# Two weight sums of a seven-product feed-forward in a tile of their own, and an earlier place for the first iteration's operand differences

## The chip, the cores and the metric

The kernel runs on one core of a Trainium2 chip. The core has a matrix engine (PE, which the profile shows as matmuls, PE, and weight loads, PEld), a vector engine (DVE), a scalar engine (ACT), a general engine (POOL) and a queue that issues most DMAs (SP). Each engine works through its own list of instructions in order; they wait for each other by semaphores alone. The metric is the device time of one launch in microseconds (us), lower is better.

## The reference, cut to what matters

One layer of a hybrid decoder: three branches, an output projection, and a gated feed-forward. The change touches the feed-forward alone, with the hidden width 2816 and the model width 1024, on 1032 token columns (1024 of a prompt, 8 of samples):

```
h = x + z @ p['w_o']
f = rmsnorm(h, p['norm_ffn'])
return h + (jax.nn.silu(f @ p['w_ffn_gate']) * (f @ p['w_ffn_up'])) @ p['w_ffn_down']
```

All is float32 to the outside. The kernel writes each operand as a high and a low part (`_hi`, `_lo`: a rounded copy, and the rest) and adds three products, hi x hi, hi x lo, lo x hi.

## The kernel before, in words

The feed-forward is the last stage, in the function `tail`. The hidden width is cut into 11 groups of 256 (`FFG`), 128 rows of hidden units twice (j = 0, 1). Group 0 is computed plainly: `first_pairs` runs four units (gate and up of j = 0, then of j = 1, `unit(0)` to `unit(3)`), then `down(0)` multiplies back and adds to the residual `h` in 16 output steps q of nine matmuls each.

Groups 1 to 10 are the iterations, each of two pairs (an even n and an odd n = 2i-2, 2i-1) and a `down(i)`. A pair makes gate and up of 128 hidden units by a scheme in which eight half-size products become seven (Winograd's form of Strassen's). With the four weight blocks A11, A12, A21, A22 it needs the sums S1 = A21 + A22, S2 = S1 - A11, S3 = A11 - A21 and S4 = A12 - S2 as weights. On the operand side it needs differences of the token halves, made once in the first iteration: `differences(q)` for q = 0 to 3 on DVE, each of four instructions that use `minus_b12(q)` of ACT, then split by `vt_high` (ACT) and `vt_low` (DVE), the last one by `vl_high` and `vl_low`.

A weight chunk is 128 x 512 values; an iteration has 18 (7 + 7 + 4). Each is split by ACT's `w_high` and then POOL's `w_low` into a ring of four places (chunk c uses c % 4), and a place is free when PE has done the product four chunks before (`slot_free`). In pair n chunk c = `first_of(n)` + r serves product r: r = 0, 1, 6 come straight from the loaded weights (`raw`), r = 2 is S2, 3 is S1, 4 is S3, 5 is S4. Before the change the four sums lie in `fw_sum`, also by c % 4, so each is made when its place of the ring is free: on DVE by `sums(n, r)` (S2 by two instructions, S4 by three from the four blocks, S3 and S1 by one), except that S2 of the even pair is made on POOL by `sums_s2`.

The order around it is written out by hand in one list for each engine (`pair`, `down`, and the lists of the first iteration). PE's `product(n, r)` waits for its weights (`flo`), for its bank of PSUM and for copies: `copy_p1`, `copy_u2` and `copy_p5` are ACT's copies of products 1, 3 and 4 (r = 0, 2, 3) into `tmp`, which PE needs before product r = 2, 4 and 5, since it goes on adding in those banks. DVE evicts the other sums into the gate halves (`g_a`, `g_b`) and up halves (`u_a`, `u_b`), scales them (`scale_a` and others), ACT takes the sigmoid (`sigma_a`, `sigma_b`), POOL multiplies (`weigh_a`, `weigh_b`), and ACT and POOL split the result for `down` (`a_high`, `a_low`). In the first iteration the same work of group 0 is `gate_one`, `sigma_one`, `weigh_one`, `up_one`, `a_high_one`, `a_low_one`; `root` (ACT's square root) and DVE's two reciprocals make the norm's factor from PE's row sums.

`tmp` has five places of 1032 columns: before, gate halves and up halves of the even pair lie in places 1 and 2, of the odd pair in 3 and 4. SP loads the next half of a pair's weights over the first (`w_load`) when the first two or three chunks are split and S4 is made (`s_done`).

Lines that the profile names: 2382, 2388 and 2394 are `copy_p1`, `copy_u2` and `copy_p5`; 2366 `w_high`; 2513 `w_low`; 2555 `a_low`; 2542 and 2544 `weigh_a`; 2880 the first eviction of a pair and 2897 the last; 2873 `scale_a`; 2859 to 2868 `sums` (2866 to 2868 are S4); 2702 PE's products; 2754 PE's `down`; 2664 PE's units; 2674 PE's row sums; 2826 and 2832 the first and last instruction of `differences`; 2836 `vt_low`; 2842 `gate_one`; 2847 `up_one`; 2342 `minus_b12`; 2356 `root`; 2532 the second half of `weigh_one`.

Of the kernel before, what the change touches and what calls it, by code (L numbers as in the profile page):

```python
# [11 lines left out]
ALU = mybir.AluOpType  # L12
# [2027 lines left out]
def tail(nc, d, per, up):  # L2040
# [12 lines left out]
    with ExitStack() as ctx:  # L2053
# [17 lines left out]
        s_done, ps_done, fhi, flo, p_mm, pev_a, pev_d, d_mm, d_two, d_ev = (  # L2071
            sem(x) for x in ("s_done", "ps_done", "fhi", "flo", "p_mm", "pev_a", "pev_d", "d_mm", "d_two", "d_ev"))
# [38 lines left out]
        fw_sum = w_sum[:].rearrange("p s (x k) m -> p (s x) k m", x=2)  # L2111

# [84 lines left out]
        def by_pool(n, r):  # L2197

            return n % 2 == 0 and r == 2

        def summed(eng, c):

            what, i, n, r = kind(c)
            if what != "pair" or r not in (2, 3, 4, 5):
                return False
            if by_pool(n, r):
                eng.wait_ge(ps_done, n // 2 + 1)
            else:
                eng.wait_ge(s_done, sums_no(n, r))
            return True  # L2210

        def sums_no(n, r):

            return 7 * (n // 2) + (r - 2 if n % 2 == 0 else r + 2)
# [4 lines left out]
        def _(sp):  # L2219
            clear_last(sp)  # L2220

            def w_load(u):
# [3 lines left out]
                elif u >= U_F + 2:  # L2226
# [3 lines left out]
                    else:  # L2230
# [56 lines left out]
        def _(act):  # L2287
# [117 lines left out]
            def a_high(n):  # L2405
# [5 lines left out]
                act.activation(a_hi[j], tmp[:, 2 + 2 * j], ACT.Copy).then_inc(ahi_done, 1)  # L2411
# [41 lines left out]
            vt_high(0)  # L2453
            root(0)
# [663 lines left out]
```

## Time and profile before

| what | value |
|---|---|
| three runs | 2521.06, 2524.44, 2527.05 us, median 2524.44 |
| the profiled execution | 2530.14 us, its span from first to last instruction 2528.4 us |
| PE, PEld busy | 2331.3 us (92%), 2140.7 us (85%) |
| DVE, ACT, POOL busy | 1365.4 us (54%), 802.8 us (32%), 794.1 us (31%) |
| mean granted clock of TensorE | 0.953 of full speed |
| HBM | 176.80 MB read, 55.08 MB written |

The feed-forward's units begin at 1801 us of the span and its first products at 1878 us; the rest of the span is ten iterations of two pairs and a `down`. A line of a timeline gives the start and the length of an instruction in us, its engine and line, output and inputs, and in brackets how long the engine had idled and what released it. "x3" is three alike in a row. Wait views give the sum, the count and the longest.

### The profile page before, as it was taken

The page shows a single profiled execution, that of the slowest core. Times are in us where ns is not written, and L with a number is a line of the kernel's source. Part 1 is how long each engine was busy: PE and PEld are TensorE (multiplying, and loading weights), DVE is VectorE, ACT ScalarE, POOL GpSimd, SP SyncE. Part 2 cuts the span into 40 slices and gives each one's busy share as a digit, 9 for nine tenths or more (in the row PEclk, how much of TensorE's full clock was granted, in tenths as well). Part 3 has the DMA queues.
Part 4 walks back from the last instruction along what each step waited for, and adds up shares of the span by engine and source line. Part 5 has one row for each costly group of instructions (what it writes and reads, how often), then busy time and mean ns, then how long its engine had stood idle before and what let it go on. Part 6 is the DMA issues. An engine that isn't in the chain of part 4 may idle for free. (4 is left out here: it accounts for less than half of the span.)

```text
span 2528.4 us, 39112 instructions
## 1 busy us (share of the span) xinstructions
PE 2331.3 (92%) x14855; PEld 2140.7 (85%) x14855; DVE 1365.4 (54%) x2419; ACT 802.8 (32%) x1531; POOL 794.1 (31%) x563
## 2 busy tenths in 40 slices
PE   7998878889999989989985989999999999999999
PEld 7997547778889778889974756799999999999999
DVE  6476012525436375465544321484577777777777
ACT  5222011233243454464434200342322222222222
POOL 2212101112211111010004122034566666666665
PEclk9998689999999989999977999999999999999999
DMA  5324516125424131121007344442211111111112
GB/s 175 107 99 135 158 38 187 57 59 192 144 57 133 53 99 49 41 75 37 30 7 210 84 138 146 160 176 92 67 42 47 46 50 44 49 51 51 51 51 101
DMA packets 135433, 226.96 MB, mean 90 GB/s; under 512 B 30842, under 2 KB 93178, under 8 KB 134652
## 3 DMA queue, kind: packets, MB, share of 16 engines
q1 hardware_dynamic: 117596, 190.98, 24.6%
q0 software_dynamic: 5664, 21.79, 2.5%
q10 hardware_dynamic: 12000, 11.80, 1.6%
q8 instruction: 119, 1.95, 0.3%
q14 instruction: 54, 0.44, 0.1%
HBM read 176.80 MB, written 55.08 MB: 92 GB/s over the span
## 5 line engine op out<-in xcount | busy, mean ns | idle before, releaser
L1129 PE MATMUL att_facc<-h_hi,att_w_hi 128*128 128x344 f32 x960 | 338.6, 353 | 59.3 <-DVE att_zf L1309 46.1
L1129 PE MATMUL att_facc<-h_lo,att_w_hi 128*128 128x344 f32 x960 | 315.9, 329 | 0.0
L1129 PE MATMUL att_facc<-h_hi,att_w_lo 128*128 128x344 f32 x960 | 315.5, 329 | 0.0
L1024 POOL TENSOR_TENSOR att_w_lo<-att_raw,att_w_hi 128x1024 fp32r<-128x1024 f32 x40 | 98.0, 2451 | 562.7 <-ACT att_w_hi L1162 562.7
L1167 ACT ACTIVATE att_pr<-att_S,att_nmx 128x63 f32<-128x63 f32 (+8 forms) x192 | 110.0, 573 | 472.1 <-DVE att_nmx L1328 471.8
L1129 PEld LDWEIGHTS att_facc<-h_hi,att_w_hi 128*128 128x128 f32 x960 | 188.9, 197 | 73.9 <-DVE att_zf L1309 43.7
L1309 DVE TENSOR_TENSOR att_zf<-att_facc,h_rstd 128x344 f32<-128x344 f32 x120 | 61.8, 515 | 295.3 <-PE att_facc L1129 294.8
L1129 PEld LDWEIGHTS att_facc<-h_lo,att_w_hi 128*128 128x128 f32 x960 | 188.9, 197 | 8.1 <-issue 7.7
L1129 PEld LDWEIGHTS att_facc<-h_hi,att_w_lo 128*128 128x128 f32 x960 | 188.5, 196 | 0.0
L2513 POOL TENSOR_TENSOR up_w_lo<-up_raw,up_w_hi 128x512 fp32r<-128x512 f32 x112 | 157.4, 1415 | 83.7 <-ACT up_w_hi L2366 83.7
L2905 DVE TENSOR_TENSOR up_z<-tl_bank,up_z 128x688 f32<-128x688 f32 x176 | 153.9, 875 | 27.5 <-PE tl_bank L2754 8.4
L2513 POOL TENSOR_TENSOR up_w_lo<-up_w_sum,up_w_hi 128x512 fp32r<-128x512 f32 x80 | 112.3, 1409 | 71.0 <-ACT up_w_hi L2366 71.0
L2702 PE MATMUL tl_bank<-up_x_hi,up_w_lo 128*128 128x258 f32 x640 | 129.0, 283 | 0.0
L2702 PE MATMUL tl_bank<-up_x_lo,up_w_hi 128*128 128x258 f32 x640 | 128.9, 283 | 0.0
L2702 PE MATMUL tl_bank<-up_x_hi,up_w_hi 128*128 128x258 f32 x640 | 128.6, 282 | 0.0
L1092 PE MATMUL att_tp<-per_ident,att_pr 128*128 128x128 f32 x592 | 105.5, 291 | 15.8 <-DVE att_pr L1337 15.8
L1179 ACT ACTIVATE att_ptr<-att_tp 63x128 f32<-63x128 f32 (+4 forms) x256 | 98.3, 410 | 68.4 <-PE att_tp L1092 67.9
L2366 ACT ACTIVATE up_w_hi<-up_raw 128x512 fp32r<-128x512 f32 x112 | 67.7, 624 | 132.0 <-PE tl_bank L2754 66.0
L1328 DVE TENSOR_REDUCE att_nmx<-att_S 128x1 f32<-128x63 f32 (+8 forms) x192 | 104.9, 547 | 6.6
L2702 PE MATMUL tl_bank<-tl_x_hi,up_w_hi 128*128 128x258 f32 x480 | 97.6, 285 | 11.7 <-POOL up_w_lo L2513 11.7
L282 POOL TENSOR_TENSOR fr_w_lo<-fr_raw,fr_w_hi 128x1024 fp32r<-128x1024 f32 x22 | 53.9, 2454 | 173.0 <-ACT fr_w_hi L301 173.0
L2754 PE MATMUL tl_bank<-tl_x_hi,up_w_hi 128*128 128x344 f32 x480 | 101.5, 319 | 0.0
(447 smaller groups left out, 5902.6 us busy)
## 6 DMA issues: line engine op xcount, KB each, us to landing
up_raw<-in_w_ff SPq DMA_DIRECT2D x66, 512.0 KB, 3.6
z<-att_zf SPq DMA_DIRECT2D x120, 172.0 KB, 3.9
att_raw<-in_w_in SPq DMA_DIRECT2D x40, 512.0 KB, 4.1
tl_tmp<-z SPq DMA_DIRECT2D x24, 516.0 KB, 6.2
fr_raw<-in_w_in SPq DMA_DIRECT2D x14, 512.0 KB, 5.6
zn<-fr_x SPq DMA_DIRECT2D x10, 516.0 KB, 2.9
fr_x<-in_xT SPq DMA_DIRECT2D x8, 644.0 KB, 9.5
up_raw<-in_w_up ACTq DMA_DIRECT2D x10, 512.0 KB, 3.8
```

Source lines behind the costliest of these rows:

```text
L1024: pool.tensor_tensor(w_lo[:, u % 2], raw[:, u % 2], w_hi[:, u % 2].bitcast(F32), ALU.subtract).then_inc(f_lo, 1)
L1092: mm = pe.transpose(tp[tg % 2][:, (t % 4) * P:(t % 4 + 1) * P], pr[:, J % 2, t * P:(t + 1) * P], per["ident"][:])
L1129: mm = pe.matmul(facc[:, 0:CW], w[:, u % 2, k, :], h[:, k, c * CW:(c + 1) * CW], start=(x == 0), stop=(x == 23))
L1167: act.activation(pr[:, J % 2, 0:n], S[J % 2][:, 0:n], ACT.Exp, bias=nmx[:, J % 2:J % 2 + 1], accum_out=rs[:, J % 2:J % 2 + 1]).then_inc(s_ ...
L1179: act.activation(ptr[0:w, vg % 4, 0:m], tp[tg % 2][0:w, 0:m], ACT.Copy).then_inc(s_te, 1)
L1309: dve.tensor_tensor(zf[:, g % 4], facc[:, 0:CW], per["rstd"][:, c * CW:(c + 1) * CW], ALU.mult).then_inc(f_ev, 1)
L1328: dve.tensor_reduce(nmx[:, J % 2:J % 2 + 1], x[:, 0:n], AX, ALU.max, negate=True).then_inc(s_max, 1)
L2366: act.activation(fw_hi[:, c % 4], w_source(c), ACT.Copy).then_inc(fhi, 1)
L2513: pool.tensor_tensor(fw_lo[:, c % 4], w_source(c), fw_hi[:, c % 4].bitcast(F32), ALU.subtract).then_inc(flo, 1)
L2702: mm = pe.matmul(a[:, b], wt[:, c % 4, p, :], part_of(*xv, p, v)[:, b * CH:(b + 1) * CH], start=r in (0, 1, 3) and p == 0 and x == 0, stop ...
L2754: mm = pe.matmul(acc[q % 2][:, b, 0:CW], wt[:, c % 4, m % 4, :], xa[:, b * CW:(b + 1) * CW], start=x == 0, stop=x == 2)
L2905: dve.tensor_tensor(chunks(h[:, m])[:, 0:2], acc[q % 2][:, 0:2, 0:CW], chunks(h[:, m])[:, 0:2], ALU.add).then_inc(d_two, 1)
```

## The change

S1 and S2 get places in `tmp[:, 1]`, outside of the ring. They are made together, S1 = A21 + A22 and S2 = S1 - A11, by `sums_two`, on POOL for the even pair and on DVE for the odd one; S4 = A12 - S2 becomes one instruction (`sum_s4`), placed on DVE with S3 (`sum_s3`) ahead of the pair's first eviction. The gate halves of both pairs now share `tmp[:, 2]`, the up halves lie in places 3 and 4, and some waits change accordingly. ACT and POOL split four chunks of the next even pair during `down` where it was three, and the order of `copy_u2`, `sigma_a` and `weigh_a` among the splits changes. In the first iteration `differences(1)` and `differences(2)`, `minus_b12(1)` to `minus_b12(3)` and a few splits move forward in the lists of DVE, ACT and POOL.

```diff
+        s1, s2 = (tmp[:, 1, x * HT:x * HT + 4 * P].rearrange("p (k m) -> p k m", k=4) for x in range(2))
...
-            t = tmp[:, 1 + 2 * (n % 2)], tmp[:, 2 + 2 * (n % 2)]
+            t = tmp[:, 2], tmp[:, 3 + n % 2]
...
-                return fw_sum[:, c % 4]
+                return s2 if r == 2 else s1 if r == 3 else fw_sum[:, c % 4]
...
+        def sums_ready(eng, n):
+            if n % 2 == 0:
                 eng.wait_ge(ps_done, n // 2 + 1)
             else:
-                eng.wait_ge(s_done, sums_no(n, r))
+                eng.wait_ge(ds_done, n // 2 + 1)
...
-                                sp.wait_ge(flo, first_of(n) + 3)
+                                sp.wait_ge(flo, first_of(n) + 2)
                                 sp.wait_ge(s_done, sums_no(n, 5))
...
             def w_high(c):
-                if not summed(act, c):
+                what, i, n, r = kind(c)
+                if what == "pair" and r in (4, 5):
+                    act.wait_ge(s_done, sums_no(n, r))
+                else:
                     slot_free(act, c)
-                    raw_in(act, c, False)
+                    if what == "pair" and r in (2, 3):
+                        sums_ready(act, n)
+                    else:
+                        raw_in(act, c, False)
...
             def copy_p1(n):
                 act.wait_ge(p_mm, NPR * n + 1)
-                if n >= 2:
-                    act.wait_ge(pev_d, 4 * n - 4)
+                if n:
+                    act.wait_ge(pev_d, 4 * n)
...
             def copy_u2(n):
-                if n >= 2:
-                    act.wait_ge(ub_done, n - 1)
+                if n:
+                    act.wait_ge(ub_done, n)
...
             def pair(n):          # ACT
                 if n % 2 == 0:
                     copy_p1(n)
-                    w_high(c + 3)
                 w_high(c + 4)
+                w_high(c + 5)
+                copy_u2(n)
                 sigma_a(n)
-                copy_u2(n)
-                w_high(c + 5)
                 w_high(c + 6)
                 copy_p5(n)
...
             vt_high(0)            # ACT, first iteration
+            minus_b12(1)
             root(0)
             w_high(4)
             root(1)
             w_high(5)
-            minus_b12(1)
+            vt_high(1)
             sigma_one(0)
-            vt_high(1)
             w_high(6)
             w_high(7)
+            minus_b12(2)
+            w_high(8)
+            vt_high(2)
             a_high_one(0)
-            minus_b12(2)
-            vt_high(2)
-            w_high(8)
+            minus_b12(3)
+            w_high(9)
             sigma_one(1)
-            w_high(9)
-            minus_b12(3)
...
-            def sums_s2(n):       # POOL
+            def sums_two(n):
-                slot_free(pool, c)
-                raw_in(pool, c, True)
+                raw_in(pool, first_of(n), True)
+                if n:
+                    pool.wait_ge(s_done, sums_no(n - 1, 5))
                 pchains[0] += 1
-                pool.tensor_tensor(to, block_of(1, 0), block_of(1, 1), ALU.add).then_inc(pch, 1)
+                pool.tensor_tensor(s1, block_of(1, 0), block_of(1, 1), ALU.add).then_inc(pch, 1)
                 pool.wait_ge(pch, pchains[0])
-                pool.tensor_tensor(to, to, block_of(0, 0), ALU.subtract).then_inc(ps_done, 1)
+                pool.tensor_tensor(s2, s1, block_of(0, 0), ALU.subtract).then_inc(ps_done, 1)
...
             def pair(n):          # POOL
-                if n % 2 == 0:
-                    w_low(c + 3)
                 w_low(c + 4)
-                weigh_a(n)
                 w_low(c + 5)
                 w_low(c + 6)
+                weigh_a(n)
                 w_low(c + 7)
...
-                for c in range(3):
-                    if c == 2:
-                        sums_s2(2 * i)
+                for c in range(4):
                     w_low(NC0 + NC * i + c)
+                    if c == 0:
+                        sums_two(2 * i)
...
+            def sums_two(n):      # DVE
+                raw_in(dve, first_of(n), True)
+                dve.wait_ge(flo, first_of(n - 1) + 4)
+                chain(dve.tensor_tensor(s1, block_of(1, 0), block_of(1, 1), ALU.add))
+                dve.tensor_tensor(s2, s1, block_of(0, 0), ALU.subtract).then_inc(ds_done, 1)
+
+            def sum_s3(n):
+                c = first_of(n) + 4
                 slot_free(dve, c)
                 raw_in(dve, c, True)
...
-                else:
-                    chain(dve.tensor_tensor(to, a12, a22, ALU.subtract))
-                    chain(dve.tensor_tensor(to, to, a11, ALU.add))
-                    dve.tensor_tensor(to, to, a21, ALU.subtract).then_inc(s_done, 1)
+                dve.tensor_tensor(fw_sum[:, c % 4], block_of(0, 0), block_of(1, 0), ALU.subtract).then_inc(s_done, 1)
+
+            def sum_s4(n):
+                c = first_of(n) + 5
+                slot_free(dve, c)
+                sums_ready(dve, n)
+                dve.tensor_tensor(fw_sum[:, c % 4], block_of(0, 1), s2, ALU.subtract).then_inc(s_done, 1)
...
             def pair(n):          # DVE
-                sums(n, 4)
+                sum_s3(n)
+                sum_s4(n)
                 dve.wait_ge(p_mm, NPR * n + 2)
                 dve.wait_ge(pev_a, 3 * n + 1)
                 dve.tensor_tensor(halves(g_a), acc_of(n, 1), halves(g_a), ALU.add).then_inc(pev_d, 1)
                 scale_a(n)
-                sums(n, 5)
...
                 if n % 2 == 0:
-                    sums(n + 1, 2)
+                    sums_two(n + 1)
...
-                if n % 2 == 0:
-                    sums(n + 1, 3)
...
-                sums(2 * i, 3)    # DVE, end of down(i)
...
             vt_low(0)             # DVE, first iteration
+            differences(1)
             dve.wait_ge(rt_done, 1)
...
             gate_one(0)
-            differences(1)
             vt_low(1)
+            differences(2)
             up_one(0)
-            differences(2)
             vt_low(2)
             gate_one(1)
             differences(3)
```

POOL's list of the first iteration changes in the same way: `w_low(8)` goes ahead of `a_low_one(0)`, `w_low(9)` ahead of `weigh_one(1)`, and `sums_two(0)` behind `w_low(NC0)`.

## Rows read from the trace of the kernel before

**Rows 1.** Waits of PE from 1400 us on: us in total, times, longest.
```profile
PE tl_bank L2702 <- POOL up_w_lo L2513: 11.7, 10, 1.2
```

**Rows 2.** Timeline of PE around the odd pair's sixth product, second iteration of pairs.
```profile
2042.00 0.41 PE L2702 MATMUL tl_bank<-up_x_hi,up_w_lo 128*128 128x258 f32 x2
2043.56 0.48 PE L2702 MATMUL tl_bank<-tl_x_hi,up_w_hi 128*128 128x258 f32 x2 [1.16 <-POOL up_w_lo L2513]
```

**Rows 3.** Timeline of PE, the first two output steps of `down(0)`.
```profile
1849.06 0.63 PE L2754 MATMUL tl_bank<-up_x_lo,up_w_hi 128*128 128x344 f32 x3
1849.53 0.63 PE L2754 MATMUL tl_bank<-up_x_hi,up_w_lo 128*128 128x344 f32 x3
...
1855.85 1.23 PE L2754 MATMUL tl_bank<-up_x_hi,up_w_hi 128*128 128x344 f32 x3 [5.69 <-DVE tl_tmp L2847]
...
1859.21 0.63 PE L2754 MATMUL tl_bank<-up_x_lo,up_w_hi 128*128 128x344 f32 x3
```

**Rows 4.** Busy us by engine (count) in a stretch; third from last: PEclk.
```profile
1855.80:1857.00 1.20, 1.15 (x4) 1.16 (x5) 1.20 (x2) 1.06 (x1) 0.03 (x1) 0.50 0.14 41
```

**Rows 5.** Timeline of DVE, end of an even pair and start of the odd one.
```profile
2028.58 0.69 DVE L2897 TENSOR_TENSOR tl_tmp<-tl_bank,tl_tmp 128x516 f32<-128x516 f32 x1
...
2033.78 0.70 DVE L2880 TENSOR_TENSOR tl_tmp<-tl_bank,tl_tmp 128x516 f32<-128x516 f32 x1 [1.70 <-PE tl_bank L2702]
2034.51 1.80 DVE L2873 TENSOR_TENSOR tl_tmp<-tl_tmp 128x516 f32<-128x516 f32 x1
2036.23 1.77 DVE L2866 TENSOR_TENSOR up_w_sum<-up_raw 128x512 f32<-128x512 f32 x1
...
2039.73 1.67 DVE L2868 TENSOR_TENSOR up_w_sum<-up_w_sum,up_raw 128x512 f32<-128x512 f32 x1
```

**Rows 6.** Timeline of POOL in the same odd pair.
```profile
2033.33 2.42 POOL L2555 TENSOR_TENSOR tl_x_lo<-tl_tmp,tl_x_hi 128x1032 fp32r<-128x1032 f32 x1
...
2042.15 1.27 POOL L2513 TENSOR_TENSOR up_w_lo<-up_w_sum,up_w_hi 128x512 fp32r<-128x512 f32 x1 [1.29 <-ACT up_w_hi L2366]
```

**Rows 7.** Timeline of ACT in the same odd pair.
```profile
2030.88 0.60 ACT L2382 ACTIVATE tl_tmp<-tl_bank 128x516 f32<-128x516 f32 x1 [1.55 <-PE tl_bank L2702]
...
2041.44 0.63 ACT L2366 ACTIVATE up_w_hi<-up_w_sum 128x512 fp32r<-128x512 f32 x1 [3.97 <-DVE up_w_sum L2868]
...
2042.50 0.58 ACT L2394 ACTIVATE tl_tmp<-tl_bank 128x516 f32<-128x516 f32 x1
```

**Rows 8.** One line's instructions: ns min/median/max, first and last start.
```profile
L2867 DVE TENSOR_TENSOR up_w_sum<-up_w_sum,up_raw x20: 692/1178/1671, 1887.1 to 2489.8; 128x512 f32<-128x512 f32 x20
```

**Rows 9.** DMA issues of the page: KB each, median us from issue to landing.
```profile
up_raw<-in_w_ff SPq DMA_DIRECT2D x66, 512.0 KB, 3.6
```

**Rows 10.** Single lines of DVE in the first iteration, as in rows 8.
```profile
L2826 DVE SCALAR_TENSOR_TENSOR tl_tmp<-up_z,tl_nvec,tl_tmp x4: 747/2168/2905, 1738.2 to 1846.6; 128x516 f32<-128x516 f32 x4
...
L2842 DVE TENSOR_TENSOR tl_tmp<-tl_bank,tl_tmp x2: 1226/1230/1233, 1818.9 to 1843.1; 128x1032 f32<-128x1032 f32 x2
...
L2847 DVE TENSOR_TENSOR tl_tmp<-tl_bank,tl_tmp x2: 1219/1222/1225, 1831.3 to 1854.6; 128x1032 f32<-128x1032 f32 x2
```

**Rows 11.** Timeline of POOL: second half of `weigh_one(1)`.
```profile
1848.02 2.73 POOL L2532 TENSOR_TENSOR tl_tmp<-tl_tmp 128x1032 f32<-128x1032 f32 x1
```

**Rows 12.** Timeline of ACT around `root(0)` and `minus_b12(1)`.
```profile
1808.04 1.28 ACT L2356 ACT_TABLE_LOAD   x1
1811.37 0.83 ACT L2356 ACTIVATE tl_tmp<-tl_bank,per_eps 128x688 f32<-128x688 f32 x1 [2.04 <-PE tl_bank L2674]
...
1815.75 0.72 ACT L2342 ACTIVATE tl_tmp<-up_z,tl_nvec 128x516 f32<-128x516 f32 x1
```

**Rows 13.** Timeline of DVE: `vt_low(0)`.
```profile
1808.06 3.18 DVE L2836 TENSOR_TENSOR up_x_lo<-tl_tmp,up_x_hi 128x2064 fp32r<-128x2064 f32 x1 [2.52 <-ACT up_x_hi L2346]
```

**Rows 14.** Timeline of PE: the last row sums before `unit(1)`.
```profile
1814.00 0.74 PE L2674 MATMUL tl_bank<-tl_tmp,per_ones 128*128 128x344 f32 x2
1814.32 0.90 PE L2664 MATMUL tl_bank<-tl_x_hi,up_w_hi 128*128 128x344 f32 x3
```

More of the change, by code:

```diff
@@ L2193, in w_source @@
                     return block_of(0 if r < 2 else 1, 0 if r == 0 else 1)
-                return fw_sum[:, c % 4]
+                return s2 if r == 2 else s1 if r == 3 else fw_sum[:, c % 4]
             return raw[:, x % 2, 4 * r:4 * r + 4]
[L2197 to L2206, printed above, removed]
+        def sums_ready(eng, n):
+            if n % 2 == 0:
                 eng.wait_ge(ps_done, n // 2 + 1)
             else:
-                eng.wait_ge(s_done, sums_no(n, r))
-            return True
+                eng.wait_ge(ds_done, n // 2 + 1)
         def sums_no(n, r):
-            return 7 * (n // 2) + (r - 2 if n % 2 == 0 else r + 2)
+            return 2 * n + r - 3
         block = ctx.enter_context(nc.Block())
@@ L2392, in copy_p5 @@
                 if n >= 2:
-                    act.wait_ge(alo_done, 2 + n - 1)
+                    act.wait_ge(alo_done, n + 1)
                 act.activation(halves(gate_up(n)[3]), acc_of(n, 3), ACT.Copy).then_inc(pev_a, 1)
@@ L2397, in sigma_a @@
                 act.wait_ge(ga_done, n + 1)
-                act.wait_ge(alo_done, 2 + n - 1)
+                if n == 0:
+                    act.wait_ge(vl_lo, 1)
+                elif n >= 2:
+                    act.wait_ge(alo_done, n + 1)
                 act.activation(gate_up(n)[2], gate_up(n)[0], ACT.Sigmoid).then_inc(sga, 1)
@@ L2410, in a_high @@
                     act.wait_ge(d_mm, 16 * (i - 1) + 8 * (j + 1))
-                act.activation(a_hi[j], tmp[:, 2 + 2 * j], ACT.Copy).then_inc(ahi_done, 1)
+                act.activation(a_hi[j], tmp[:, 3 + j], ACT.Copy).then_inc(ahi_done, 1)
             def pair(n):
@@ L2476, in _ @@
             w_high(NC0 + 2)
+            w_high(NC0 + 3)
             vl_high(1)
@@ L2596, in _ @@
             w_low(7)
+            w_low(8)
             a_low_one(0)
-            w_low(8)
+            w_low(9)
             weigh_one(1)
-            w_low(9)
             w_low(10)
@@ L2604, in _ @@
             w_low(NC0)
+            sums_two(0)
             vl_low(0)
             w_low(NC0 + 1)
-            sums_s2(0)
             w_low(NC0 + 2)
+            w_low(NC0 + 3)
             vl_low(1)
@@ L2612, in _ @@
                 pair(2 * i - 1)
-                for c in range(3):
-                    if c == 2:
-                        sums_s2(2 * i)
+                for c in range(4):
                     w_low(NC0 + NC * i + c)
+                    if c == 0:
+                        sums_two(2 * i)
         @block.tensor
@@ L2847, in up_one @@
                 dve.tensor_tensor(chunks(g), acc[1][:, :, 0:CW], chunks(g), ALU.mult).then_inc(gu_ev, 1)
-            def sums(n, r):
-                if n >= 2 * (FFG - 1):
-                    return
-                c = first_of(n) + r
-                to = fw_sum[:, c % 4]
-                a11, a12, a21, a22 = (block_of(x, y) for x in range(2) for y in range(2))
+            def sums_two(n):
[5 more added lines that the diff above has]
+                c = first_of(n) + 4
                 slot_free(dve, c)
                 raw_in(dve, c, True)
-                if r == 2:
-                    chain(dve.tensor_tensor(to, a21, a22, ALU.add))
-                    dve.tensor_tensor(to, to, a11, ALU.subtract).then_inc(s_done, 1)
-                elif r == 3:
-                    dve.tensor_tensor(to, a21, a22, ALU.add).then_inc(s_done, 1)
-                elif r == 4:
-                    dve.tensor_tensor(to, a11, a21, ALU.subtract).then_inc(s_done, 1)
-                else:
-                    chain(dve.tensor_tensor(to, a12, a22, ALU.subtract))
-                    chain(dve.tensor_tensor(to, to, a11, ALU.add))
-                    dve.tensor_tensor(to, to, a21, ALU.subtract).then_inc(s_done, 1)
+                dve.tensor_tensor(fw_sum[:, c % 4], block_of(0, 0), block_of(1, 0), ALU.subtract).then_inc(s_done, 1)
[4 more added lines that the diff above has]
+                dve.tensor_tensor(fw_sum[:, c % 4], block_of(0, 1), s2, ALU.subtract).then_inc(s_done, 1)
             def scale_a(n):
```

8 lines of the change are left out of this document (3 added, 5 removed).

## The prediction

> **What bounds the kernel now.** Read the share of busy time by engine first: TensorE (PE) is busy nearly all through the feed-forward, so the last 650 us are its instruction stream plus the places where it stands still. The view of who waited for whom, cut to PE and that stretch, then shows what can be won at all. Its longest entry is ten waits of 1.2 us, one per iteration, released by POOL's `w_low` [rows 1]. The reader should next see in PE's timeline where the gap lies: between the fifth and the sixth product of the odd pair, with nothing missing elsewhere in the iteration [rows 2]. The start-to-start loss is larger than the idle figure, because the ends of matmuls overlap: the two matmuls at 2042.00 follow each other by 0.12, so the next was due at 2042.24 and came at 2043.56, 1.32 us late; the first two after it took 0.48 instead of 0.41. I count 1.39 us an iteration, 13.9 us over ten.
>
> The second stall is single: in `down(0)` PE ran its first output group at 1848.6 to 1850.0 and stood until 1855.85 for DVE's `up_one(1)` [rows 3]. Due at 1850.00, late by 5.85. Behind it four groups of three matmuls took from 1855.85 to 1859.21, 3.36 us where 0.47 each (1.88, the distance of the two groups before the stall) is normal: PE had stood for 5.7 us, and the granted clock there is 0.50, that is the 1.2 GHz level [rows 4]. That is 1.47 more, 7.3 in all. Nothing in the tail offers more than these 13.9 + 7.3 = 21.2 us.
>
> **The change, part by part. The ten gaps.** Walk back from the gap in an odd pair. PE waited for POOL (2042.15, 1.27), which waited for ACT's `w_high` of S4 (2041.44, 0.63), which waited for DVE's third S4 instruction, 2039.73 to 2041.40 [rows 5, 6, 7]. Before it DVE did the eviction at 2033.78, `scale_a` for 1.80, then three S4 instructions of 1.77, 1.67 and 1.67, in a row. Each costs 0.69 alone and 1.67 when POOL reads SBUF beside it: the same line shows both [rows 8]. The reader sees the mechanism in the times: `scale_a` ends 0.55 after POOL's 2.42 us `a_low` (2033.33 to 2035.75) has ended. A DVE instruction with two SBUF inputs waits for the POOL instruction in flight, and POOL then for it.
>
> The change takes two of the three S4 instructions out (S4 = A12 - S2, S2 kept in a tile), and puts the one left before the eviction. Over an iteration DVE does six such instructions fewer (twelve to six); POOL keeps its count, and ACT also. Products follow each other by 2.90 us (ACT sees the odd pair's first end at 2030.88, DVE the second at 2033.78 [rows 5, 7]). Without the gap I place the odd pair's events so:
> - S4 starts at 2033.78, but `a_low` holds POOL until 2035.75, so it ends at 2036.3 (before: 2041.4). The eviction follows to 2037.0, `scale_a`, blocked once by `w_low`, to 2038.1.
> - ACT: `w_high` of S4 2036.35 to 2037.0, then `copy_u2` at the third product's end (2036.7) to 2037.6, `sigma_a` at 2038.15, `w_high(c+6)`, then `copy_p5` at the fourth product's end, 2039.6 to 2040.2 (before 2042.50 [rows 7]).
> - POOL: `w_low` of S3 2036.3 to 2037.55, of S4 2038.1 to 2039.35, of c+6 to 2040.7, `weigh_a` to 2043.3.
> PE wants S3 and `copy_u2` for the fifth product at 2039.6: both there 2.0 us ahead. It wants S4 and `copy_p5` for the sixth at 2042.4: there 3.0 and 2.2 ahead. c+6 for the seventh at 2045.3 is 4.6 ahead. So the whole gap goes, 13.9 us; less only if S4 and what follows is held by two more POOL instructions than I count.
>
> What hides the rest. S1 and S2 of the odd pair take the place of the S2 pair of instructions on DVE behind the even pair's last products, with equal counts. S3 stays at its product's end. The tile `tmp[:, 2]` now serves both pairs, so `copy_p1` of the odd pair waits for the even pair's last eviction: that ends at 2028.58 + 0.69 = 2029.3, and `copy_p1` starts at 2030.88 for another reason [rows 5, 7]; 1.6 us of cover, and the product behind it starts at 2033.6, so it must slip 3.6 us before PE notices. Behind `copy_p1` ACT holds `w_high` of S1, `a_high`, S3 and S4. `weigh_a` moves behind two `w_low` on POOL (2.6 us); its user is the last eviction, which in the odd pair starts at 2049 by my walk, against 2043.3. SP loads the next weights after S4 as before, now 4 to 5 us sooner, 3.6 us to landing [rows 9]; an earlier load into a free buffer costs nothing. During `down` POOL makes S1 and S2 one chunk earlier, where it stands idle, and S1's split falls at `down`'s end, 8.7 us before the fourth product.
>
> **The first iteration.** `differences(1)` goes before the reciprocals and `differences(2)` before `up_one(0)`; `minus_b12(3)` goes before `sigma_one(1)`. What this pays: before, `differences(3)` could start only at 1846.6 and pushed `up_one(1)` to 1854.6, though PE's operands for it ended at 1848.6 [rows 3, 10]. Now `differences(3)` finds its ACT input done and starts right behind `gate_one(1)`, which I place between 1841.5 and the 1843.1 of before [rows 10]. It ends at 1842.7 to 1844.4; four difference instructions take 0.75 each alone and up to 2.9 behind POOL's long ones [rows 10]; `weigh_one(1)` ended at 1850.75 and moves with `gate_one(1)` to 1849.4 or later [rows 11]. Taking two of the four as blocked, `up_one(1)` runs 1850.0 to 1851.2. Floor: unit 3 seen ended at 1849.15, plus 1.23, is 1850.4. Ceiling: nothing gained by `gate_one` and all four blocked as before, 8.0 us, 1844.4 + 8.0 + 1.2 = 1853.6. Stall at the second group 0.9 (0.1 to 3.3), and at this length the ten gaps, whose restart row shows 0.48 for 0.41, let me expect no 1.2 GHz stretch.
>
> What it costs: ACT now does `minus_b12(1)` before `root(0)`, waiting for DVE's `vt_low(0)` to end at 1811.24 [rows 12, 13]; 0.72 puts it at 1812.0. Only then comes the table load for the square root, 1.28 us, which now has nothing to hide it; before it ran at 1808.04 in a wait [rows 12]. No row shows a load followed at once by its user. From below it costs 1.28; from above the 3.33 between the load's start and its user's, 1808.04 to 1811.37. I take 1.28, the duration itself. Then `root(0)`, 0.83, ends at 1814.1 (ceiling 1816.2), and PE, which wants it at 1814.00 for the row sums [rows 14], stands 0.3 us (ceiling 2.4).
>
> The Trainium skill, "ScalarE: Activation LUTs", section "What ACT_TABLE_LOAD costs", says that a switch costs the load of about 1283 ns, which the trace shows to the digit, and a drain of about 1380 ns behind it, which no row here can show, since both loads stand in waits. By that page `root(0)` would end at 1815.5, and PE would stand some 1.6 us instead of 0.3: an estimate that would take 1.3 us off the gain.
>
> `differences(1)` takes 3 us before the reciprocals, which so start at 1815.0 instead of at `root(0)`'s end, 1812.2 [rows 12], and `gate_one(0)` comes at 1821.7 instead of 1818.9; PE's unit 2 needs it at 1825.9 (three units of 11.4 lie between 1814.3 and 1848.6 [rows 3, 14]), covered. `up_one(0)` behind `differences(2)` comes at 1834.8 instead of 1831.3 [rows 10]; it ends at 1836.0, unit 3 needs it at 1837.5. That cover is the thin one, 1.5 us; two more blocked instructions would cost 0.5 us of PE.
>
> Sum here: 7.3 before, 0.3 + 0.9 + 0.1 for a restart after: 6.0 us gained (0 to 7.2).
>
> **Sum.** 13.9 + 6.0 = 19.9 us. The profiled execution took 2530.1 (span 2528.4, 1.7 around it), so 2510.2 by its own time. It lies 5.7 above the median of the three runs, 2524.4; the gaps are counts of the same instructions in each run, so I take the same 19.9 from the median: 2504.5, -0.8%.
>
> **Rivals.**
> - *First stage gains nothing*: `up_one(1)` comes as late by another way, POOL's `weigh_one` and blocked differences, or the exposed table load eats it. For: two thin covers there and a chain through three engines. Against: `minus_b12(3)` was the wait that ended last. 2524.4 - 13.9 = 2510.5.
> - *Half the gaps stay*: S4 waits behind `a_low` and another POOL instruction or two, and `copy_u2`, queued behind S4's `w_high` on ACT, comes late for the fifth product. Each blocked turn is 1.75; the cover 2.0; two more leave 1.5 us a pair, as much as now. 2524.4 - 6 = 2518.5.
> - *Slower*: the shared `tmp[:, 2]`. DVE's S1 and S2 for the odd pair stand ahead of the even pair's last eviction and wait for the odd pair's weights; `copy_p1` waits for that eviction and PE's third product for `copy_p1`. It decides from 2032.9 on (now 2029.3). Landing 6 us later than it does would cost 2.5 us in each of ten iterations, 25, against 20 gained: 2529.5. Against: that load waits for the split of c+6, which my walk has earlier, and landed in time.
> - *It doesn't do what it says*: the gap has two releasers, S4's split and `copy_p5`; if `copy_p5` were late by itself the gap would stay. But it stood behind S4 on ACT [rows 7]. 2524.
>
> **Chances.** Forecast 0.72, first stage nothing 0.13, half the gaps 0.08, slower 0.04, nothing 0.03. The range 2500 to 2516 holds the first two whole: below, all 21.2 us and 3 us of scatter between runs; above, 13.9 less a few. Faster by over 0.2% (5 us, what a measurement of this kernel can tell): the first two and most of the third, 0.90; within, 0.06; slower 0.04.
>
> **What would show it.** In the after trace no PE wait on `w_low` in the odd pairs, iterations 1.4 us shorter, S4 ending about 5 us earlier than before, one DVE line for it at 0.7 or 1.7 and not three. At `down(0)` a stall near 1 us for `up_one(1)` and none of the 0.50 clock; a short stall before the row sums at 1814 for `root(0)`. It is wrong if PE shows a new wait on `copy_p1`, on `copy_u2` or on `up_one(0)`, or if `down(0)` still ends at 1878.

## The result, and the profile after

| | before | after | difference |
|---|---|---|---|
| median of 4 runs each, us | 2523.32 (2521.06 to 2527.05) | 2500.91 (2498.64 to 2501.83) | -22.4 |
| ratio, 95% | | 0.9909 (0.9894 to 0.9924) | |
| span of the profiled execution, us | 2528.4 | 2498.3 | -30.1 |
| instructions | 39112 | 39073 | -39 |
| DVE busy us (instructions) | 1365.4 (2419) | 1287.7 (2359) | -77.7 (-60) |

The 60 instructions that DVE lost are the six in each of ten iterations. The two spans differ by more than the medians, so the span is cut at marks that both kernels have, into a stage A (the first iteration) and a stage B (the ten others). PE's timeline gives them: the first matmul of `unit(0)` (L2664) and the first of the first product (L2702).

| kernel | `unit(0)` starts | first product | stage A, between them | stage B, from there to the end | A + B |
|---|---|---|---|---|---|
| before | 1801.5 | 1878.6 | 77.1 | 649.8 | 726.9 |
| after | 1791.2 | 1862.6 | 71.4 | 635.7 | 707.1 |

The feed-forward is 19.8 us shorter: 5.7 in its first iteration and 14.1 in the ten others. The other 10.3 us of the spans lie ahead of `unit(0)`, in code that the change does not touch.

Who waited for whom on PE from 1780 us on (total, times, longest) has one line left beside [rows 1], whose ten waits are gone:

```profile
PE tl_bank L2754 <- DVE tl_tmp L2847: 1.1, 1, 1.1
```

That one wait in PE's timeline, the first output steps of `down(0)`, against [rows 3]:

```profile
1839.50 0.63 PE L2754 MATMUL tl_bank<-up_x_hi,up_w_lo 128*128 128x344 f32 x3
1841.24 0.74 PE L2754 MATMUL tl_bank<-up_x_hi,up_w_hi 128*128 128x344 f32 x3 [1.10 <-DVE tl_tmp L2847]
1841.82 0.63 PE L2754 MATMUL tl_bank<-up_x_lo,up_w_hi 128*128 128x344 f32 x3
```

The group due at 1839.97 came at 1841.24, 1.27 late, and the next one 0.58 after it instead of 0.47: 1.38 us lost, against 7.3 before. Busy time by engine in two stretches, behind that wait and over one iteration and more of pairs (third from last: the granted clock), against [rows 4]:

```profile
1841.20:1844.00 2.80, 2.76 (x17) 2.77 (x18) 2.23 (x4) 1.07 (x1) 2.80 (x2) 1.00 0.23 47
1990.00:2190.00 200.00, 200.00 (x1531) 200.00 (x1530) 122.33 (x167) 59.41 (x97) 128.61 (x89) 1.00 0.17 51
```

PE is busy for all of the 200 us, at a clock of 1.00. The odd pair of the second iteration, DVE's timeline, against [rows 5]:

```profile
2009.81 0.69 DVE L2895 TENSOR_TENSOR tl_tmp<-tl_bank,tl_tmp 128x516 f32<-128x516 f32 x1
...
2015.01 2.51 DVE L2866 TENSOR_TENSOR up_w_sum<-up_raw,tl_tmp 128x512 f32<-128x512 f32 x1 [2.16 <-PE tl_bank L2702]
2017.44 0.68 DVE L2879 TENSOR_TENSOR tl_tmp<-tl_bank,tl_tmp 128x516 f32<-128x516 f32 x1
```

L2866 is S4, one instruction now, and L2879 the eviction, with `scale_a` behind it. POOL in the same pair, against [rows 6]: `a_low`, then the two splits of S3 and S4 in one row.

```profile
2014.56 2.41 POOL L2556 TENSOR_TENSOR tl_x_lo<-tl_tmp,tl_x_hi 128x1032 fp32r<-128x1032 f32 x1
2016.93 3.46 POOL L2515 TENSOR_TENSOR up_w_lo<-up_w_sum,up_w_hi 128x512 fp32r<-128x512 f32 x2
```

S4 ends 0.55 us behind the end of `a_low`: 2014.56 + 2.41 + 0.55 = 2017.52. ACT, against [rows 7]: `copy_p1`, S4's `w_high`, `copy_u2`, `copy_p5`.

```profile
2012.11 0.60 ACT L2381 ACTIVATE tl_tmp<-tl_bank 128x516 f32<-128x516 f32 x1 [1.50 <-PE tl_bank L2702]
...
2017.55 0.63 ACT L2365 ACTIVATE up_w_hi<-up_w_sum 128x512 fp32r<-128x512 f32 x1 [2.85 <-DVE up_w_sum L2866]
2018.09 0.58 ACT L2387 ACTIVATE tl_tmp<-tl_bank 128x516 f32<-128x516 f32 x1
...
2020.78 0.60 ACT L2393 ACTIVATE tl_tmp<-tl_bank 128x516 f32<-128x516 f32 x1 [0.36 <-PE tl_bank L2702]
```

`copy_p5` now waits for PE's product and not for S4. The first iteration on DVE (`gate_one(0)`, `up_one(0)`, `gate_one(1)`, two of `differences(3)`, `up_one(1)`), against [rows 10]:

```profile
1811.32 1.23 DVE L2842 TENSOR_TENSOR tl_tmp<-tl_bank,tl_tmp 128x1032 f32<-128x1032 f32 x1
...
1825.11 1.22 DVE L2847 TENSOR_TENSOR tl_tmp<-tl_bank,tl_tmp 128x1032 f32<-128x1032 f32 x1
...
1831.83 1.23 DVE L2842 TENSOR_TENSOR tl_tmp<-tl_bank,tl_tmp 128x1032 f32<-128x1032 f32 x1 [2.33 <-POOL up_x_lo L2537]
...
1834.31 2.91 DVE L2831 SCALAR_TENSOR_TENSOR tl_tmp<-up_z,per_vec,tl_tmp 128x516 f32<-128x516 f32 x1
1837.25 2.79 DVE L2832 SCALAR_TENSOR_TENSOR tl_tmp<-up_z,per_vec,tl_tmp 128x516 f32<-128x516 f32 x1
1839.96 1.22 DVE L2847 TENSOR_TENSOR tl_tmp<-tl_bank,tl_tmp 128x1032 f32<-128x1032 f32 x1
```

POOL's second half of `weigh_one(1)`, against [rows 11], is what the last difference waited behind:

```profile
1836.74 2.75 POOL L2533 TENSOR_TENSOR tl_tmp<-tl_tmp 128x1032 f32<-128x1032 f32 x1
```

ACT from `minus_b12(1)`, which waits for `vt_low(0)` (L2836), to `root(0)`, against [rows 12, 13], and PE at the row sums that need it, against [rows 14]:

```profile
1800.96 0.73 ACT L2335 ACTIVATE tl_tmp<-up_z,tl_nvec 128x516 f32<-128x516 f32 x1 [3.25 <-DVE up_x_lo L2836]
1801.70 1.28 ACT L2349 ACT_TABLE_LOAD   x1
1803.00 0.83 ACT L2349 ACTIVATE tl_tmp<-tl_bank,per_eps 128x688 f32<-128x688 f32 x1
```

```profile
1803.22 0.64 PE L2664 MATMUL tl_bank<-tl_x_hi,up_w_lo 128*128 128x344 f32 x3
1803.88 0.85 PE L2674 MATMUL tl_bank<-tl_tmp,per_ones 128*128 128x344 f32 x2
1804.31 0.90 PE L2664 MATMUL tl_bank<-tl_x_hi,up_w_hi 128*128 128x344 f32 x3
```

The row sums were due at 1803.69 (three matmuls, 0.47) and came at 1803.88, and the step behind them is 0.43 instead of 0.32: 0.3 us. The weights' transfers of [rows 9] stand at the same 3.6 us.

### The profile page after: what moved, and what is told of

The parts are those of the page before. It is cut to its first block and busy times, and to the rows that moved or that the text cites. A ratio compares the mean times of both kernels' runs of the same rounds, so it can differ in the third digit from the quotient of the medians.

```text
span 2498.3 us, 39073 instructions
## 1 busy us (share of the span) xinstructions
PE 2321.0 (93%) x14855; PEld 2132.4 (85%) x14855; DVE 1287.7 (52%) x2359; ACT 805.1 (32%) x1531; POOL 786.0 (31%) x563
## 5 line engine op out<-in xcount | busy, mean ns | idle before, releaser
L2702 PE MATMUL tl_bank<-up_x_hi,up_w_lo 128*128 128x258 f32 x640 | 129.0, 283 | 0.0
L2702 PE MATMUL tl_bank<-up_x_lo,up_w_hi 128*128 128x258 f32 x640 | 129.0, 283 | 0.0
L2702 PE MATMUL tl_bank<-up_x_hi,up_w_hi 128*128 128x258 f32 x640 | 128.5, 282 | 0.0
L2754 PE MATMUL tl_bank<-tl_x_hi,up_w_lo 128*128 128x344 f32 x480 | 101.3, 319 | 0.0
L2754 PE MATMUL tl_bank<-tl_x_lo,up_w_hi 128*128 128x344 f32 x480 | 101.3, 319 | 0.0
```

The lines of the kernel that those rows point to most:

```text
L2702: mm = pe.matmul(a[:, b], wt[:, c % 4, p, :], part_of(*xv, p, v)[:, b * CH:(b + 1) * CH], start=r in (0, 1, 3) and p == 0 and x == 0, stop ...
L2754: mm = pe.matmul(acc[q % 2][:, b, 0:CW], wt[:, c % 4, m % 4, :], xa[:, b * CW:(b + 1) * CW], start=x == 0, stop=x == 2)
```

## Experiments

Single times scatter by several us, so each experiment is read by the same marks; its median and ratio stand beside them. The expectations give the marks of before and after as 77.0 and 650.0, 71.4 and 635.9, read from weight loads; the table has the matmuls, up to 0.2 apart.

| run | median us (runs) | ratio to before, 95% | `unit(0)` starts | A | B | A + B |
|---|---|---|---|---|---|---|
| first iteration alone | 2521.40 (12) | 0.9979 (0.9966 to 0.9992) | 1791.3 | 71.4 | 649.5 | 720.9 |
| tile alone | 2512.16 (8) | 0.9951 (0.9935 to 0.9968) | 1790.6 | 77.9 | 635.7 | 713.6 |
| `minus_b12(3)` alone | 2517.73 (1) | - | 1792.4 | 73.9 | 649.6 | 723.5 |
| after, again | 2507.29 (6) | 0.9932 (0.9912 to 0.9951) | 1793.4 | 71.4 | 635.7 | 707.1 |
| S4 in three | 2513.93 (4) | 0.9958 (0.9932 to 0.9985) | 1797.1 | 71.4 | 643.0 | 714.4 |
| S4 late | 2504.56 (2) | 0.9922 (0.9893 to 0.9951) | 1794.9 | 71.4 | 637.8 | 709.1 |
| S4 in three, late | 2516.66 (1) | - | 1791.0 | 71.4 | 652.5 | 723.9 |
| pad of one | 2514.24 (5) | 0.9958 (0.9932 to 0.9983) | 1798.6 | 71.4 | 644.5 | 715.8 |
| pad of two | 2549.34 (2) | 1.0099 (1.0070 to 1.0128) | 1792.6 | 71.4 | 683.5 | 754.9 |
| early load | 2501.58 (1) | - | 1793.0 | 71.1 | 635.7 | 706.8 |
| early load, `up_one(1)` early | 2502.51 (4) | 0.9907 (0.9890 to 0.9923) | 1794.4 | 71.9 | 635.7 | 707.6 |

**Two parts, or one?** The kernel before with only the new order of its first iteration (ACT, POOL and DVE lists as in the change, the pairs as before):

```diff
+            minus_b12(1)
             root(0)
...
+            differences(1)
             dve.wait_ge(rt_done, 1)
...
+            differences(2)
             up_one(0)
-            differences(2)
```

> The kernel before with the changed order of the first iteration alone (ACT, DVE and POOL lists), the weight sums as before. Marks: from the first matmul of unit(0) to the first product (77.0 us before, 71.4 after the whole change), and from there to the end of the span (650.0 before, 635.9 after). Theory, the change is two separate gains: first mark 71.4, second 650.0, so 5.6 us faster than before (2517.7 against 2523.3), and the ten waits of 1.2 us for the split of S4 all still there. Rival, the gain in the median is more than the two stages show (22.4 us against 19.7) because something ahead of the feed-forward became faster too: then this kernel or the one with the tile alone gains some 3 us more than its marks.

The kernel after with the old order of the first iteration:

```diff
-            minus_b12(1)
             root(0)
...
+            minus_b12(1)
             sigma_one(0)
...
-            differences(2)
             up_one(0)
+            differences(2)
```

> The changed kernel with the first iteration's order of before: only the weight sums with their tile and what goes with them. Theory: first mark 77.0 (the 5.7 us wait of down(0) and the stretch at half clock are back), second 635.9, so 14.1 us faster than before (2509.2 against 2523.3). Rival, the parts need each other: the second mark above 637 or the first not 77.

The first has A of after and B of before, the second B of after and A of before (0.8 longer, see the last section): the parts add. By the times too: 0.9979 x 0.9951 = 0.9930, and the kernel after in the same series 0.9932 (0.9912 to 0.9951).

> The changed kernel once more. Theory, the gain is 19.7 us, what the two stages show, and the rest of the 22.4 between the medians is scatter of what runs ahead of the feed-forward: marks 71.4 and 635.9 to 0.3, the start of unit(0) elsewhere by some us (1801.4 and 1791.0 in the two profiles), and a difference to before between 17 and 23. Rival, the change also shortens what runs ahead: unit(0) starts near 1791 again and the difference is 22 or more.

The repeat gives the same A and B to 0.1 us, while its median is 6.4 above that of the first series. Its first product is at 1864.8, and over all profiles here `unit(0)` starts between 1790.6 and 1801.5; the profile of before is the latest of them. The first iteration alone runs the same code as before ahead of `unit(0)` and starts it 10.2 us sooner. The difference builds up in several stages of PE, 2.6 us by the first matmul of L681 at 242 us and 6.9 by that of L1642 at 1374, so the change does not account for it.

**One instruction of the new order.** The kernel before with one line moved:

```diff
+            minus_b12(3)
             sigma_one(1)
             w_high(9)
-            minus_b12(3)
```

> The kernel before with one move: ACT does minus_b12(3) ahead of sigma_one(1) and not behind w_high(9). Theory, that input was the wait that ended last for differences(3): it starts right behind gate_one(1), 2.2 us sooner, and the wait of down(0) for up_one(1) falls from 5.7 to about 3 us; if that is too short for a drop of the granted clock, the first mark falls from 77.0 to 73 to 73.5, else to 74.3. Rival, the DVE order and the differences blocked beside POOL decide: up_one(1) comes within 1 us of its old place, first mark 76 or more.

A is 3.2 us shorter, a little over half of the 5.7: this input was the wait that ended last. The other moves bring the remaining 2.5; they were not run one by one. Only 1.2 of it is waiting (2.3 against 1.1). PE's timeline of this run behind the wait shows what else the wait cost:

```profile
1843.34 0.74 PE L2754 MATMUL tl_bank<-up_x_hi,up_w_hi 128*128 128x344 f32 x3 [2.32 <-DVE tl_tmp L2847]
1843.91 0.64 PE L2754 MATMUL tl_bank<-up_x_lo,up_w_hi 128*128 128x344 f32 x3
1844.38 0.78 PE L2754 MATMUL tl_bank<-up_x_hi,up_w_lo 128*128 128x344 f32 x3
1844.96 1.06 PE L2754 MATMUL tl_bank<-up_x_hi,up_w_hi 128*128 128x344 f32 x3
1845.82 1.06 PE L2754 MATMUL tl_bank<-up_x_lo,up_w_hi 128*128 128x344 f32 x3
```

and the granted clock of the stretch behind it:

```profile
1845.00:1847.00 2.00, 2.00 (x9) 2.00 (x9) 1.30 (x2) 0.00 (x0) 2.00 (x2) 0.50 0.74 219
```

After a wait of 2.3 us PE restarts at full rate and stands at the 1.2 GHz level (granted clock 0.50) 1.6 us later: groups 0.86 apart instead of 0.47, and five groups take 1.6 us longer (1844.38 to 1848.31). Behind the wait of 1.1 us in the kernel after, the clock stayed at 1.00. So the 2.5 us are 1.2 of waiting and 1.6 of half rate, less the 0.3 at the row sums that only the kernel after has.

**Which property of S4 pays: its count or its place?** Three chained instructions again, in the new place:

```diff
-                dve.tensor_tensor(fw_sum[:, c % 4], block_of(0, 1), s2, ALU.subtract)
+                chain(dve.tensor_tensor(to, block_of(0, 1), block_of(1, 1), ALU.subtract))
+                chain(dve.tensor_tensor(to, to, block_of(0, 0), ALU.add))
+                dve.tensor_tensor(to, to, block_of(1, 0), ALU.subtract)
```

> The changed kernel, but S4 is made of three DVE instructions from the four blocks again, at its new place ahead of the eviction. Theory, the number of instructions counts because each can lose a turn to POOL: in the odd pair the first waits for a_low, the second for the split of S3, the third runs free, S4 is ready 2.5 us later than now, copy_u2 behind it on ACT comes late for the fifth product: about 1 us of PE wait in each odd pair, 10 us over all, second mark 646 instead of 635.9. Rival, the place alone made the gain: no PE wait, second mark below 637.

PE's waits, then DVE's three instructions in the odd pair:

```profile
PE tl_bank L2702 <- ACT tl_tmp L2387: 4.0, 10, 0.4
```

```profile
2022.29 2.51 DVE L2867 TENSOR_TENSOR up_w_sum<-up_raw 128x512 f32<-128x512 f32 x1 [2.16 <-PE tl_bank L2702]
...
2024.83 1.66 DVE L2868 TENSOR_TENSOR up_w_sum<-up_w_sum,up_raw 128x512 f32<-128x512 f32 x1
2026.53 0.69 DVE L2869 TENSOR_TENSOR up_w_sum<-up_w_sum,up_raw 128x512 f32<-128x512 f32 x1
```

S4 ends 4.9 us after its start instead of 2.5, `copy_u2` (L2387), queued on ACT behind S4's `w_high`, is 0.40 us late for the fifth product, and B loses 7.3 us, 0.73 an iteration (0.68 in nine of them). This is the rival of the half gaps, provoked. S4 as one instruction, moved behind `scale_a`, where it stood before:

```diff
-                sum_s4(n)
                 ...
                 scale_a(n)
+                sum_s4(n)
```

> The changed kernel with S4 as one instruction, but behind scale_a as before the change. Theory: S4 of the odd pair ends some 2 us later, since scale_a waits for a_low and S4 for one more split; copy_u2 just misses the fifth product: 0.1 to 0.2 us of wait in each odd pair, second mark 637 to 638. Rival, the place is what counts: the gap of 1.2 us is back, second mark 648 to 650.

B is 2.1 us longer, 0.21 an iteration. The number is the one expected, but the cause is not: PE runs the fifth product as in the kernel after, with `copy_u2` in time, and loses the 0.21 in the third output step of `down`. One more of DVE's scaling instructions at the odd pair's end meets POOL: L2889 takes 1.59 us here and 0.69 in the kernel after. DVE's evictions of `down` start later by it, and a bank comes free late. The first group of PE's third step is followed by the next after 0.68 us instead of 0.47:

```profile
2031.41 1.59 DVE L2889 TENSOR_TENSOR tl_tmp<-tl_tmp 128x516 f32<-128x516 f32 x1
...
2036.15 0.84 PE L2754 MATMUL tl_bank<-tl_x_hi,up_w_hi 128*128 128x344 f32 x3
```

Both together:

> The changed kernel with both parts of S4 undone: three instructions, and behind scale_a. Theory, place and number add up to what the gap was: S4 of the odd pair ends some 3.2 us later than now, and copy_u2 waits behind its split on ACT: 1.6 us of PE in each odd pair, second mark 652 (649.8 before the change); the granted clock stays up at this length. Rival, the two do not add (0.7 and 0.2 us by themselves): second mark 645 to 646.

```profile
PE tl_bank L2702 <- ACT tl_tmp L2387: 11.3, 10, 1.1
```

B is 652.5, 16.8 above after: 1.68 an iteration, where the single prices 0.73 + 0.21 give 0.94, so the rival's 645 to 646 is out. In one iteration placed beside the kernel after, PE loses 1.40 at the fifth product and 0.27 in the third output step of `down`. At the fifth product the place alone cost nothing and the three instructions alone 0.67: the two delays use up one cover. Of the 14.1 us of stage B, one instruction in the old place keeps 12.0 and three in the new place 6.8. What else the change holds (the tile for S1 and S2, the shared gate tile, the orders of ACT and POOL) won nothing by itself here, since B is 2.7 above before; the tile is what makes S4 one instruction. The new gap also lies elsewhere, at the fifth product and `copy_u2`, which the change put behind S4's `w_high`. The granted clock is 1.00 over a stretch of 200 us with three of these waits:

```profile
1990.00:2190.00 200.00, 196.61 (x1485) 195.11 (x1484) 134.51 (x181) 56.55 (x92) 121.63 (x85) 1.00 0.16 48
```

**The shared tile.** The rival on the slower side needs the even pair's last eviction late. A DVE instruction ahead of it, whose result goes to a place that is not read again, makes it late by 3.37 us, or by twice that:

```diff
                 dve.wait_ge(wa_done, n + 1)
+                if n % 2 == 0:
+                    chain(dve.reciprocal(u_a, rstd[:, 0:HT]))   # twice in the second
                 dve.tensor_tensor(halves(u_a), acc_of(n, 6), halves(g_a), ALU.mult)
```

> The changed kernel with one DVE instruction more in each even pair, ahead of its last eviction: a reciprocal of 516 columns into a place that is not read again (3.4 us by its 344 columns in 2.25). It asks how much cover the shared gate tile has. Theory, PE notices only when the last eviction ends more than 3.6 us late: copy_p1 of the odd pair ends at the end of its second product, 0 to 0.5 us of wait in each of ten iterations, second mark 636 to 641. Rival, the tile has no such cover: 1.5 us or more each, second mark 651 or more.

PE's waits with one:

```profile
PE tl_bank L2702 <- POOL up_w_lo L2515: 3.5, 10, 0.4
```

POOL of that odd pair shows why, S1's split, `a_low`, and S3's and S4's split in a row:

```profile
2024.34 1.66 POOL L2515 TENSOR_TENSOR up_w_lo<-tl_tmp,up_w_hi 128x512 fp32r<-128x512 f32 x1 [2.90 <-ACT up_w_hi L2365]
2025.96 2.89 POOL L2556 TENSOR_TENSOR tl_x_lo<-tl_tmp,tl_x_hi 128x1032 fp32r<-128x1032 f32 x1
2028.80 2.53 POOL L2515 TENSOR_TENSOR up_w_lo<-up_w_sum,up_w_hi 128x512 fp32r<-128x512 f32 x2
```

Both theories missed the place. `copy_p1` was late by less than its product needs, but S1's `w_high` and `a_high` stand behind it on ACT, POOL's splits behind those, and S3's split, 2028.80 to 2030.1, came 0.35 late for the fifth product. B loses 8.8 us, 0.88 an iteration, where 0 to 0.5 was expected: in one iteration placed beside the kernel after, 0.57 at the fifth product and 0.28 around the third output step of `down`.

> The same with two such reciprocals, 6.7 us. Theory: the last eviction is 3.1 to 3.3 us past the point from which PE waits for copy_p1, so 3.2 to 3.6 us in each iteration, second mark 668 to 672, and the kernel is slower than before the change by some 13 to 16 us. Rival, the other waits of the odd pair take it up: 1 to 2 us each, second mark 646 to 656.

PE's waits with two, its timeline at one of them, and the clock there:

```profile
PE tl_bank L2702 <- ACT tl_tmp L2381: 31.0, 10, 3.1
```

```profile
2025.91 0.40 PE L2702 MATMUL tl_bank<-tl_x_hi,up_w_lo 128*128 128x258 f32 x2
2029.41 0.80 PE L2702 MATMUL tl_bank<-up_x_hi,up_w_hi 128*128 128x258 f32 x2 [3.09 <-ACT tl_tmp L2381]
2030.00 0.63 PE L2702 MATMUL tl_bank<-up_x_lo,up_w_hi 128*128 128x258 f32 x2
2030.43 0.63 PE L2702 MATMUL tl_bank<-up_x_hi,up_w_lo 128*128 128x258 f32 x2
```

```profile
2029.40:2032.00 2.60, 2.59 (x12) 2.60 (x13) 2.35 (x3) 2.46 (x4) 2.05 (x2) 0.50 0.42 96
```

Now `copy_p1` (L2381) is the releaser, as the rival said, and the kernel is slower than before. The price is 4.8 us an iteration and not 3.2 to 3.6: the group due at 2026.15 comes 3.26 late, and behind it the pairs of matmuls stand 0.43 apart instead of 0.24 at a clock of 0.50. Eight of the ten waits are followed by such a stretch. Behind the second and the tenth, as long as the others, the clock stayed up, and these iterations lose 3.9 us, 3.4 at the wait and 0.5 at the fifth product and in `down`; of the second:

```profile
1962.40:1965.00 2.60, 2.60 (x21) 2.60 (x22) 2.35 (x3) 2.45 (x4) 2.06 (x2) 1.00 0.42 90
```

**What is left in the first iteration.** A square root of one column, whose result `root(0)` overwrites, ahead of `minus_b12(1)`, so that the table load falls into ACT's wait:

```diff
+            act.wait_ge(sum_done, KT)
+            act.activation(rstd[:, 0:1], per["eps"][:, 0:1], ACT.Sqrt).then_inc(ld_done, 1)
+            act.wait_ge(ld_done, 1)
             minus_b12(1)
             root(0)
```

> The changed kernel, with one square root of a single column on ACT ahead of minus_b12(1), so that the table load comes while ACT waits for vt_low(0). Theory, the 0.3 us that PE stands before the row sums is the load of 1.28 us with nothing to hide it: root(0) starts behind minus_b12(1) at once, PE does not wait, first mark 71.1 instead of 71.4. Rival: the load is needed again behind minus_b12(1), or DVE's differences(1) and not root(0) is the bound there: 71.4 or more.

ACT there:

```profile
1799.53 1.28 ACT L2456 ACT_TABLE_LOAD   x1
1800.83 0.20 ACT L2456 ACTIVATE tl_tmp<-per_eps 128x1 f32<-128x1 f32 x1
```

A is 71.1, 0.3 less: the exposed load was the whole stall before the row sums. Then, in addition, `up_one(1)` ahead of the last instruction of `differences(3)`:

```diff
-            differences(3)
-            up_one(1)
+            differences(3, lambda: up_one(1))   # called before its last instruction
```

> The same, and up_one(1) goes ahead of the last of the four instructions of differences(3), which now waits for POOL's weigh_one(1) just as up_one(1) does. Theory: up_one(1) starts 0.45 us sooner, the wait of down(0) falls from 1.1 to 0.65, first mark 70.7, second unchanged at 635.7; time as the changed kernel within what the runs can tell. Rival: the last difference instruction, now between up_one(1) and the first eviction of down(0), makes PE's third output step late by as much: first mark 71.1 or more.

```profile
PE tl_bank L2757 <- DVE up_z L2906: 0.8, 1, 0.8
PE tl_bank L2757 <- DVE tl_tmp L2852: 0.7, 1, 0.7
```

The wait for `up_one(1)` falls from 1.1 to 0.7, but the evictions of `down(0)` (L2906) now stand behind the displaced difference, and PE waits 0.8 for a bank: A is 71.9, worse. Neither version beats the kernel after by more than its times scatter.

## Why the prediction was right

Sum: 13.9 + 6.0 = 19.9 us forecast, 14.1 + 5.7 = 19.8 measured between marks. The medians differ by 22.4, 2.5 more than forecast; the repeat's by 18.1 (2525.35 - 2507.29), 1.8 less. The two medians of the kernel after, 6.4 apart, lie 3.6 below and 2.8 above the forecast 2504.5 and cannot check it closer; the two stages repeat to 0.1 us, so the sum is checked on them.

**The ten gaps** went whole, by the steps of the walk. Counted from `copy_p1`'s start, S4 was to end at 5.4 and ended at 5.41; `copy_u2` was to end at 6.7 (6.56), `copy_p5` to start at 8.7 (8.67), c+6's split to end at 9.8 (9.7). S4 ends 5.1 us earlier than before, an iteration is 1.41 shorter on average (1.39). The cover of `copy_p1` behind the last eviction is 1.61 (1.6). That S4's price is paid behind `a_low` was the step that mattered: 2.51 us measured for an instruction of 0.69, and the 2.0 us of cover ahead of the fifth product is what the run of three instructions overran, by 0.40 (S4 2.4 us later).

**The first iteration.** From `unit(0)`'s start (1801.5 there, 1791.2 here): `minus_b12(1)` ends at 10.5 (forecast 10.5), `root(0)` at 12.6 (12.6), `gate_one(0)` starts at 20.1 (20.2), `gate_one(1)` at 40.6 (40.0 to 41.6), `up_one(1)` at 48.8 (48.5). Two of the four differences were blocked, as assumed. `up_one(0)` came at 33.9 and not 33.3, since all four instructions of `differences(2)` stood behind POOL; its thin cover of 1.5 held. The term that was mis-sized is the stall at `down(0)`: 1.38 against 0.9 + 0.1. Its 1850.0 for `up_one(1)` took the early end of the bracket of `gate_one(1)` (40.0), which came at 40.6. The stall at the row sums was 0.3, as forecast, and no 1.2 GHz stretch came. A wait was left out: `gate_one(1)` stood 2.33 us for POOL's `a_low_one(0)`. It fell inside the bracket, but `up_one(1)` hangs behind it. POOL was free at 1833.03 and began `weigh_one(1)` at 1834.24, so by an estimate from these rows up to 1.2 us may be owed to it; no run takes it away. The 1849.4 that the prediction has for the end of `weigh_one(1)` is 1849.1 by its own bracket, and nothing hangs on it.

`root(0)` starts at 1803.00, 0.02 behind the end of the load, and `minus_b12(1)` ends 0.01 ahead of it. The Trainium skill, "ScalarE: Activation LUTs", section "What ACT_TABLE_LOAD costs", has a drain of about 1380 ns beside the load, and does not say on which side; the load's 1283 ns agrees with the 1.28 of the row, and no drain stands on either side of it, here or in the early load. The prediction said that no row shows a load followed at once by its user. The trace of before had such loads ahead of the feed-forward, and one of them settles the doubt without the change:

```profile
554.08 1.28 ACT L1206 ACT_TABLE_LOAD   x1
555.37 4.29 ACT L1206 ACTIVATE att_ri<-att_ri,att_par 128x1032 f32<-128x1032 f32 x4
```

**The rivals.** First stage nothing: out, A is 5.7 us shorter, with the new order alone too. Doing nothing: out, `copy_p5` starts at its product's end. Half gaps: the mechanism is real, with three instructions in the new place it takes back 7.3 of the 14.1 us, with one it does not begin; the 2518.5 given for it has all ten gaps stay, not half. Slower: real from a delay between 3.4 and 6.7 us on, but its first loss comes by another way than named, S3's split and not `copy_p1`, and from a smaller delay. The delay of 6 us that was priced at 25 us was not run. At 6.7 us the wait was the 3.1 of that walk, but the price 4.8, by the 1.2 GHz stretch that the walk left out.

**Open.** Why the profile of before has `unit(0)` 3 to 11 us later than every other one was not settled: the kernels with only one part start it at 1790.6 to 1792.4 alike, one with a pad at 1798.6, and there is one profile of the kernel before.

## What to carry to other kernels

Cut the span at marks that both kernels share before reading a difference of a few us: here two stages of the kernel after repeat to 0.1 us while its whole times move by ten. When a gap has one releaser, walk each engine's queue forward without it and write down by how much every operand is early; the smallest of these covers (2.0 us here) tells how many more blocked instructions the stage bears, and two delays that share a cover can cost more together than their single prices. An instruction whose input or tile comes late is paid for by all that is queued behind it, so look for the first loss two queues further on, and place two kernels' iterations side by side: the 0.21 us in `down`, lost in two steps of 0.1, stood in no wait view.

## What the runs showed of the hardware

A short wait inside dense matmul work cost 0.2 to 0.3 us more than the idle time that the profile shows: 1.39 for 1.16 in the gaps before, 1.38 for 1.10 in the kernel after, 1.40 for 1.13 in the last S4 run and 0.67 for 0.40 in the first. All of these left the granted clock at 1.00. The waits of 2.3 and 5.7 us and eight of the ten of 3.1 us were followed by a stretch at 0.50, two of 3.1 us were not. So the price of the same wait is not fixed. With the old first iteration and the new tile PE waited in `down(0)` as long as before:

```profile
PE tl_bank L2754 <- DVE tl_tmp L2847: 5.7, 1, 5.7
```

but its half-rate work reached from 1844.9 to 1849.9, six groups instead of four, and stage A was 77.9 instead of 77.1. By the granted clock the stretch at 0.50 lies from 1843.0 to 1849.8 here and from 1852.1 to 1858.9 before, where PE came back at 1855.85: less of this one fell into the wait.

A DVE instruction with two SBUF inputs that meets a POOL instruction in flight ended 0.54 to 0.56 us behind its end in these three cases: 2017.52 behind 2016.97, 2024.80 behind 2024.24, and 2026.49 behind 2025.95.
